# VectorE's order at the seams of a group loop: scans ahead of sums, and two low parts ahead of a scaling

## The chip, the cores and the metric

The kernel runs on the eight NeuronCores of one Trainium2 chip. The work is cut by tokens: six cores share the sample of 2048 tokens, two the prompt of 512, and each core computes 342 tokens of output by itself, without talking to the others. All cores run the same program on other data. The metric is the device time of the slowest core in microseconds; lower is better. A core has five engines that run their own instruction streams and meet at semaphores: TensorE (PE, with its weight loads as PEld), VectorE (DVE), ScalarE (ACT), GpSimd (POOL) and SyncE (SP), which issues DMAs.

## What is computed

An encoder layer on float32: layer norm, one wide projection, a gated linear attention (GLA) in both directions beside a neighbourhood attention, an output projection, a second norm, a gated MLP with a short convolution, a third norm. The part that matters here is the state of the GLA that a core needs from all tokens outside its own 342:

```python
def gla_chunked(q, k, v, log_a):
    b = jnp.cumsum(log_a.reshape(B, H, n, GLA_CHUNK, dk), axis=3)
    ...
    u = jnp.einsum('bhnjd,bhnjv->nbhdv', k_end, v)
    decay = jnp.exp(b_last[:, :, :, 0, :]).transpose(2, 0, 1, 3)
    def step(s, inp):
        d_c, u_c = inp
        return d_c[..., None] * s + u_c, s
    _, s_prev = lax.scan(step, jnp.zeros((B, H, dk, dv), q.dtype), (decay, u))

def gla_mixer(...):
    la_f = jax.nn.log_sigmoid((lr_f @ w_gate_fwd + b_gate_fwd).astype(jnp.float32)) / GLA_TAU
```

Instead of the state itself the kernel sums, over all outside tokens, the decayed key times the normed token row (`kx`), and multiplies that sum by the value weights later. The decay of a token is the exponential of a running sum of gates.

## The kernel before, in words

**Precision.** Every matmul of weight is done in three passes (lines 110 to 112), with each operand split into a high part (a rounded copy, made by ScalarE) and a low part (the difference, made by VectorE or GpSimd).

**Stage one, the groups.** The outside tokens come in NG = 5 groups of 342, each in 3 tiles of 114 rows. For group g TensorE computes the gates into two PSUM banks (2 and 3, for p = 0 and 1). ScalarE turns them into a softplus: `soften_part` for each p (Abs and Relu, lines 656 and 657), then `end_soften` (Exp and Ln, lines 663 and 665). VectorE then runs two scans (L1073), the running sums of gates. Only then may TensorE overwrite these banks with the keys (24 matmuls for each p), since the scans read them. ScalarE and VectorE make decayed keys of them, TensorE turns these and multiplies them with the tokens into banks 4 to 7 (p = 0 in 4 and 5, p = 1 in 6 and 7), and `add_sums(g, p)` on VectorE (L1025 for g = 0, else L1027; two instructions, one for each direction) adds the product into `kx`, which frees the banks.

Beside that, the tiles of the next group are normed (`measure_x`, `level_x` on VectorE, `root_x` on ScalarE, `centre_x` on GpSimd) and turned on TensorE: `turn(T)`, eight transposes (L1390) into the same banks 4 to 7 or 0 and 1. `turn_hi` on ScalarE (L640) and `turn_lo` on VectorE (L1006) take the high and low part out of PSUM. The second tile of a group waits for the sum p = 0 of the group two before, the third tile for p = 1.

**The seam to stage two.** The core's own tokens and their surroundings are seven window tiles, called W0 to W6 here. In the last group their turns stand between the product matmuls: W2, W3 and W4 after the first three quarters, W5 after the last. Their PSUM banks are few: W5's turn needs the low part of W3 taken out, the own low-rank matmuls (L1399, L1400) need that of W4, and the query and key projection needs W5's before its second weight unit and W6's before its third, as those units write the banks of W5 and W6. The finished sums are scaled by the norm's gain, `gain_sums(p)` (L1116), and shifted, `shift_sums(p)` (L1122). Both read `kx` and `gains` from SBUF, while `turn_lo`, `add_sums` and the scans read PSUM and one tile of SBUF.

**Weights** come in units of 128x1024. ScalarE's `split_hi` (L425) and GpSimd's `split_lo` (L432) make their parts. Here units 2 to 5 are the query and key units, called 0 to 3 of that projection: unit 0's `split_hi` stands behind `turn_hi(W2)`, unit 1's behind W3, unit 2's behind W5, unit 3's behind W6, and the next ones behind the copies of the projection's results.

The order on each engine is the order in which the code issues; no scheduler moves anything.

Of the kernel before, what the change touches and what calls it, by code (L numbers as in the profile page):

```python
# [46 lines left out]
NG, GT = 5, 3  # L47
# [67 lines left out]
def encoder(nc, a, y_out):  # L115
    xln_own = nc.dram_tensor("xln_own", (M, D), F32).ap()
    with ExitStack() as ctx:
# [241 lines left out]
        def z_bank(g, p):  # L359

            return PAIR_BANK[p] if g else 6 + p
# [242 lines left out]
        def _(act):  # L604
# [54 lines left out]
            def end_soften(g):  # L659

                sums = er[:, :, 1:GRP + 1]
                act.wait_ge(soft_step, 6 * g + 4)
                act.activation(sums, sums, ACT.Exp, scale=-1.0).then_inc(soft_step, 1)
                act.wait_ge(soft_step, 6 * g + 5)
                act.activation(sums, sums, ACT.Ln, bias=1.0).then_inc(soft_step, 1)
# [26 lines left out]
            for g in range(NG):  # L692
                tiles = next_tiles(g)

                def split_x_hi(t):
                    T = g * GT + t
                    if t == 0:
                        need(act, kx_done, g)
                        act.wait_ge(w_lo, NPAIR)
                        act.wait_ge(key_shifted, 1)  # L700
                    x_is_ready(act, T)
                    act.activation(x_hi[T][0:GR, :], x_tile[T][0:GR, :], ACT.Copy).then_inc(x_split_hi, 1)

                if g < NG - 1:
                    turn_hi(tiles[0])
                if g == 0:
                    root_x(2 * GT - 1)
                split_x_hi(0)
                act.wait_ge(scanned, NPAIR * (g + 1))
                need(act, kd_turned, NPAIR * g)  # L710
                act.activation(zr, er[:, :, 0:GRP], ACT.Exp, scale=-1.0 / TAU).then_inc(d_done, 1)
                act.wait_ge(d_done, g + 1)
                if g < NG - 1:
                    act.activation(er[:, :, 0:1], er[:, :, GRP:GRP + 1], ACT.Identity,
                                   bias=lead[:, g + 1:g + 2], scale=flags[:, 2, g + 1:g + 2]).then_inc(carried, 1)
                split_x_hi(1)
                for T in NORMED_LATE[g - 1][:1] if g else ():
                    root_x(T)
                    scale_x(T)
                if g < NG - 1:  # L720
                    turn_hi(tiles[1])
                    turn_hi(tiles[2])
                split_x_hi(2)
                for T in NORMED_LATE[g - 1][1:] if g else ():
                    root_x(T)
                    scale_x(T)
                def sum_keys(p):
                    act.activation(er[:, p, 1:GRP + 1], zr[:, p, :], ACT.Copy,
                                   accum_out=key_sums[:, p, g:g + 1]).then_inc(kd_summed, 1)

                if g == NG - 1:
                    turn_hi(WINDOWS[0])
                for p in range(NPAIR):
                    cols = slice(p * P, (p + 1) * P)
                    if p == 0:
                        need(act, kx_done, g)
                    elif g < NG - 1:
                        act.wait_ge(carried, g + 1)
                        sum_keys(0)
                        copy_low_rank(g + 1)  # L740
                    act.wait_ge(kd_turned, NPAIR * g + p + 1)
                    act.activation(kd_tok[0][0:GR, :, cols], ps[0:GR, PAIR_BANK[p], 0:GT * P].rearrange("p (t n) -> p t n", t=GT),
                                   ACT.Copy).then_inc(kd_hi, 1)
                if g == NG - 1:
                    turn_hi(WINDOWS[1])
                    sum_keys(0)
                sum_keys(1)
                if g < NG - 1:
                    root_x(NORMED_IN[g][0])
                    soften_part(g + 1, 0)  # L750
                    for T in NORMED_IN[g][1:2]:
                        root_x(T)
                    soften_part(g + 1, 1)
                    for T in NORMED_IN[g][2:3]:
                        root_x(T)
                    end_soften(g + 1)
                    for T in NORMED_IN[g]:
                        if T in X_BY_ACT:
                            scale_x(T)
# [211 lines left out]
        def _(dve):  # L971
# [36 lines left out]
            def split_x_lo(T):  # L1008
# [2 lines left out]
                x = x_tile[T][0:GR, :]  # L1011
                dve.tensor_tensor(x_lo[T][0:GR, :], x, x_hi[T][0:GR, :].bitcast(F32), ALU.subtract).then_inc(x_split_lo, 1)

            def add_sums(g, p):
                dve.wait_ge((kx_half, kx_done)[p], g + 1)
                group = ps[:, 4 + 2 * p:6 + 2 * p, :].rearrange("p b n -> p (b n)")
                if g == 0:
                    dve.wait_ge(w_lo, NPAIR)
                    dve.wait_ge(bg_set, 1)
                else:  # L1020
                    dve.wait_ge(kx_read, 2 * g)
                for d in range(2):
                    part = kx[:, d, p * D:(p + 1) * D]
                    if g == 0:
                        ins = dve.tensor_scalar(part, group, flags[:, d, g:g + 1], None, ALU.mult)  # L1025
                    else:
                        ins = dve.scalar_tensor_tensor(part, group, flags[:, d, g:g + 1], part, ALU.mult, ALU.add)  # L1027
                ins.then_inc(kx_read, 1)
# [35 lines left out]
            dve.tensor_copy(key_shift[:], ps[:, SHIFT_BANK[1], NPAIR * P:NPAIR * (P + 1)]).then_inc(key_shift_set, 1)  # L1064
            for g in range(NG):
                tiles = next_tiles(g)
                dve.wait_ge(soft_step, 6 * (g + 1))
                if g:
                    dve.wait_ge(carried, g)
                else:  # L1070
                    dve.wait_ge(set_done, 3)
                for p in range(NPAIR):
                    dve.tensor_tensor_scan(er[:, p, 1:GRP + 1], ps[:, z_bank(g, p), 0:GRP], er[:, p, 1:GRP + 1], er[:, p, 0:1],  # L1073
                                           ALU.add, ALU.add).then_inc(scanned, 1)
                for T in NORMED_LATE[g - 1] if g else ():
                    measure_x(T)
                if g:
                    add_sums(g - 1, 1)
                else:
                    level_x(GT + 2)  # L1080
                for p in range(NPAIR):
                    if g < NG - 1:
                        for T in (tiles[:1], tiles[1:])[p]:
                            turn_lo(T)
                    elif p == 0:
                        split_x_lo(NREMOTE - GT)
                    if p == 0:
                        dve.wait_ge(d_done, g + 1)
                        dve.wait_ge(key_shift_set, 2)
                    dve.wait_ge(keys_ready, NPAIR * g + p + 1)  # L1090
                    dve.scalar_tensor_tensor(zr[:, p, :], ps[:, PAIR_BANK[p], 0:GRP], key_shift[:, p:p + 1], zr[:, p, :],
                                             ALU.add, ALU.mult).then_inc(kd_done, 1)
                if g == NG - 1:
                    turn_lo(WINDOWS[0])
                for p in range(NPAIR):
                    dve.wait_ge(kd_hi, NPAIR * g + p + 1)
                    cols = slice(p * P, (p + 1) * P)
                    dve.tensor_tensor(kd_tok[1][0:GR, :, cols],
                                      ps[0:GR, PAIR_BANK[p], 0:GT * P].rearrange("p (t n) -> p t n", t=GT),
                                      kd_tok[0][0:GR, :, cols].bitcast(F32), ALU.subtract).then_inc(kd_lo, 1)  # L1100
                if g == NG - 1:
                    turn_lo(WINDOWS[1])
                for T in NORMED_IN[g]:
                    measure_x(T)
                    if T - 1 in X_BY_DVE and T - 1 in NORMED_IN[g]:
                        level_x(T - 1)
                if g == NG - 1:
                    turn_lo(WINDOWS[2])
                add_sums(g, 0)
            whole = kx.rearrange("p d (i n) -> p d i n", i=NPAIR)  # L1110

            def gain_sums(p):
# [5 lines left out]
            def shift_sums(p):  # L1118
                dve.wait_ge(sides_summed, 1)
                for d in range(2):  # L1120
                    dve.wait_ge(kx_gained, 2 * p + d + 1)
                    dve.scalar_tensor_tensor(whole[:, d, p], gains[:, 1, :], side_sums[:, d, p:p + 1], whole[:, d, p],  # L1122
                                             ALU.mult, ALU.add).then_inc(kx_whole, 1)

            gain_sums(0)
            dve.wait_ge(kd_summed, NPAIR * NG)
            for d in range(2):
# [1 line left out]
                                  ALU.mult).then_inc(sides_cut, 1)  # L1129
            dve.wait_ge(sides_cut, 2)  # L1130
            dve.tensor_reduce(side_sums[:], side_parts[:], mybir.AxisListType.X, ALU.add).then_inc(sides_summed, 1)
            turn_lo(WINDOWS[3])
            turn_lo(WINDOWS[4])
            shift_sums(0)
            turn_lo(WINDOWS[5])
            add_sums(NG - 1, 1)
# [855 lines left out]
```

## Time and profile before

| | us |
|---|---|
| median of 3 runs | 716.11 (715.64 to 717.07) |
| the profiled execution | 716.13 |
| its span on the slowest core (core 1) | 714.0 |
| spans of all cores | 710.1 to 714.0 |

| engine of core 1 | busy us | share of the span |
|---|---|---|
| PE | 669.5 | 94% |
| DVE | 353.4 | 49% |
| ACT | 334.1 | 47% |
| POOL | 350.4 | 49% |

The span runs from the first to the last instruction; 2.1 us lie around it. Stage one with its seam takes the first 175 us. In the rows, a number in brackets is the idle time before an instruction and what ended it; "issue" means that the profile shows no waker. PEclk is the granted clock of TensorE as a share of 2.4 GHz; 0.50 is 1.2 GHz. A row with x2 or more merges neighbours of one form; its duration goes from the start of the first to the end of the last.

### The profile page before, as it was taken

How to read it: one execution, taken by the hardware profiler on the slowest of the kernel's cores; microseconds unless marked ns; L12 is line 12 of the kernel's file. 1: busy time of each engine (PE TensorE's matmuls, PEld its weight loads, DVE VectorE, ACT ScalarE, POOL GpSimd, SP SyncE). 2: the span in 40 equal slices, each digit the busy share in tenths (PEclk: the TensorE clock that was granted, in tenths of full speed). 3: DMA queues.
4: the chain of work that ended last, by engine and by line, in shares of the span. 5: the costliest groups of instructions: out<-in, count | busy, mean ns of one | idle time of the engine just before them, and what ended most of it. 6: DMA issues, size and time to landing. Idle time of an engine off the chain costs nothing.

```text
span 714.0 us, 9909 instructions; the slowest of 8 cores (710.1 to 714.0 us)
## 1 busy us (share of the span) xinstructions
PE 669.5 (94%) x3906; PEld 570.7 (80%) x3906; DVE 353.4 (49%) x573; ACT 334.1 (47%) x607; POOL 350.4 (49%) x163
## 2 busy tenths in 40 slices
PE   3999999989999999998989996999999999999995
PEld 2778877868878998775656775999999999877763
DVE  5777895693219200015883238366666666400018
ACT  3757767634262522137775232545555455422210
POOL 1356697747234634212004150477777777755640
PEclk9999999999999999996999998899999999999998
DMA  8943200523422213213741401444344443434302
GB/s 227 246 152 79 78 1 2 168 88 114 143 90 90 88 60 118 88 48 99 228 136 59 140 30 58 149 148 148 126 147 141 143 150 121 142 126 143 119 31 79
DMA packets 25264, 81.13 MB, mean 114 GB/s; under 512 B 3469, under 2 KB 4190, under 8 KB 25218
## 3 DMA queue, kind: packets, MB, share of 16 engines
q1 hardware_dynamic: 24886, 80.21, 35.5%
q8 instruction: 31, 0.51, 0.3%
q10 hardware_dynamic: 332, 0.29, 0.2%
q14 instruction: 15, 0.12, 0.1%
HBM read 76.27 MB, written 2.81 MB: 111 GB/s over the span
## 4 chain that ended last, share of the span: by engine, by line
PE 82%; DVE 8%; ACT 4%; issue 4%; DMA 1%; POOLq 0%; POOL 0%; DVEq 0%; SPq 0%; ACTq 0%
PE ps L110 24%; PE ps L112 23%; PE ps L111 23%; PE ps L1390 2%; DVE stats L973 2%; PE ps L1399 1%; PE ps L1400 1%; ACT big L864 1%; PE ps L1716 1%; PE ps L1649 1%; ACT big L873 1%; PE ps L1424 1%; PE ps L1721 1%; DMA big<-in_x_remote 1%; ACT big L882 1%
## 5 line engine op out<-in xcount | busy, mean ns | idle before, releaser
L432 POOL TENSOR_TENSOR w_split<-w_raw,w_split 128x1024 fp32r<-128x1024 f32 x94 | 229.8, 2449 | 193.6 <-ACT w_split L425 193.6
L425 ACT ACTIVATE w_split<-w_raw 128x1024 fp32r<-128x1024 f32 x94 | 99.1, 1054 | 108.0 <-PE ps L112 105.1
L110 PE MATMUL ps<-mid_r,w_split 128*128 128x344 f32 x352 | 113.7, 323 | 2.8 <-DVE mid_r L1341 2.8
L111 PE MATMUL ps<-mid_r,w_split 128*128 128x344 f32 x352 | 113.2, 322 | 0.0
L112 PE MATMUL ps<-mid_r,w_split 128*128 128x344 f32 x352 | 113.1, 321 | 0.0
L110 PE MATMUL ps<-w_split,big_r 128*128 128x512 f32 (+2 forms) x260 | 103.5, 398 | 2.1 <-POOL w_split L432 1.6
L112 PE MATMUL ps<-w_split,big_r 128*128 128x512 f32 (+2 forms) x260 | 102.4, 394 | 0.0
L111 PE MATMUL ps<-w_split,big_r 128*128 128x512 f32 (+2 forms) x260 | 102.3, 393 | 0.0
L110 PEld LDWEIGHTS ps<-mid_r,w_split 128*128 128x128 f32 x352 | 67.0, 190 | 3.1 <-DVE mid_r L1341 3.1
L111 PEld LDWEIGHTS ps<-mid_r,w_split 128*128 128x128 f32 x352 | 67.0, 190 | 0.0
L112 PEld LDWEIGHTS ps<-mid_r,w_split 128*128 128x128 f32 x352 | 67.0, 190 | 0.0
L110 PEld LDWEIGHTS ps<-w_split,big_r 128*128 128x128 f32 (+2 forms) x260 | 46.1, 177 | 16.7 <-POOL w_split L432 2.0
L112 PEld LDWEIGHTS ps<-w_split,big_r 128*128 128x128 f32 (+2 forms) x260 | 46.0, 177 | 14.4
L111 PEld LDWEIGHTS ps<-w_split,big_r 128*128 128x128 f32 (+2 forms) x260 | 46.1, 177 | 13.6
L1348 DVE SCALAR_TENSOR_TENSOR qk_area<-ps,conv,qk_area 128x342 f32<-128x342 f32 x44 | 25.2, 574 | 63.8 <-ACT qk_area L944 63.8
L1362 DVE TENSOR_TENSOR qk_area<-qk_area 128x342 f32<-128x342 f32 x22 | 54.4, 2471 | 2.4 <-DVE qk_area L1350 0.4
L1294 DVE SCALAR_TENSOR_TENSOR kx_area<-kx_area,ps 128x512 f32<-128x512 f32 (+1 forms) x12 | 8.2, 680 | 86.9 <-PE ps L112 86.7
L112 PE MATMUL ps<-big_r,w_split 128*128 128x344 f32 (+2 forms) x140 | 47.6, 340 | 0.0
L110 PE MATMUL ps<-big_r,w_split 128*128 128x344 f32 (+1 forms) x128 | 42.9, 335 | 0.0
L111 PE MATMUL ps<-big_r,w_split 128*128 128x344 f32 (+1 forms) x128 | 42.9, 335 | 0.0
L1178 DVE COPY mid<-ps 128x512 f32<-128x512 f32 x3 | 1.9, 683 | 80.9 <-PE ps L112 80.9
L432 POOL TENSOR_TENSOR mid_r<-w_raw,mid_r 128x1024 fp32r<-128x1024 f32 x5 | 11.7, 2354 | 60.5 <-ACT mid_r L425 60.5
(212 smaller groups left out, 1308.0 us busy)
## 6 DMA issues: line engine op xcount, KB each, us to landing
w_raw<-in_w_units SPq DMA_DIRECT2D x100, 512.0 KB, 3.3
big<-in_bias SPq DMA_DIRECT2D x24, 304.0 KB, 3.7
big<-in_x_remote SPq DMA_DIRECT2D x9, 448.0 KB
w_split_x<-in_x_window SPq DMA_DIRECT2D x6, 512.0 KB, 12.3
vg_area<-in_x_remote SPq DMA_DIRECT2D x6, 448.0 KB
qk_area<-vg_area SPq DMA_DIRECT2D x4, 344.0 KB, 5.2
gains<-in_ln_g SPq DMA_DIRECT2D x2, 512.0 KB, 5.8
gains<-in_ln_b SPq DMA_DIRECT2D x2, 512.0 KB, 7.0
```

What stands on the lines that cost most here:

```text
L110: pe.matmul(out, lh, rh, start=first, stop=False)
L111: pe.matmul(out, lh, rl, start=False, stop=False)
L112: return pe.matmul(out, ll, rh, start=False, stop=last)
L425: act.activation(w_of(n)[0], raw_of(n), ACT.Copy).then_inc(w_hi, 1)
L432: pool.tensor_tensor(lo, raw_of(n), hi.bitcast(F32), ALU.subtract).then_inc(w_lo, 1)
L864: act.activation(p_of, p_of, ACT.Exp, bias=nmax[0:rows, i:i + 1], scale=-1.0, accum_out=psum_p[0:rows, i:i + 1]).then_inc(p_done, 1)
L873: act.activation(pt[:, n % 4, 0:4, 0:rows], ps[:, 4 + n % 2, :].rearrange("p (k q) -> p k q", k=4)[:, :, 0:rows], ACT.Copy).then_inc(pt_ac ...
L973: dve.bn_stats(stats[0:rows, L % SRING, half, :], tile[:, half * HALF:(half + 1) * HALF]).then_inc(stat_done, 1)
L1294: dve.scalar_tensor_tensor(x1[0:rows, t, cols], x1[0:rows, t, cols], ALPHA, ps[0:rows, banks[t][half], :], ALU.mult, ALU.add).then_inc(add ...
L1348: dve.scalar_tensor_tensor(to, ps[:, j % 8, 0:OWN], conv[:, fc, part, 0:1], to, ALU.mult, ALU.add).then_inc(tap_prev, 1)
L1362: dve.tensor_tensor(prod[:, fc % 2, :], taps[:, 2 * fc % 4, :], taps[:, (2 * fc + 1) % 4, :], ALU.mult).then_inc(prod_done, 1)
L1390: mm = pe.transpose(ps[:, turn_bank(T) + half, k * rows:(k + 1) * rows], x_tile[T][0:rows, kc * P:(kc + 1) * P], ident[0:rows, 0:rows])
```

## The change

Four things are reordered. No instruction is added or removed, and TensorE's, GpSimd's and SyncE's streams stay as they are.

- VectorE, between groups: the two scans of group g + 1 now stand ahead of both `add_sums(g, 0)` and `add_sums(g, 1)`. Before, `add_sums(g, 0)` came first, then the scans, then the measuring of late tiles, then `add_sums(g, 1)`.
- ScalarE, between groups: `end_soften(g + 1)` stands ahead of the root of the last tile of the next group.
- VectorE, at the seam: `turn_lo(W3)` and `turn_lo(W4)` stand ahead of `gain_sums(0)` and the small side sums, instead of behind them.
- The scans are put into a function, `scan_gates`, with the waits as they were.

```diff
@@ ScalarE
                     soften_part(g + 1, 1)
+                    end_soften(g + 1)
                     for T in NORMED_IN[g][2:3]:
                         root_x(T)
-                    end_soften(g + 1)
@@ VectorE
+            def scan_gates(g):
+                dve.wait_ge(soft_step, 6 * (g + 1))
+                if g:
+                    dve.wait_ge(carried, g)
+                else:
+                    dve.wait_ge(set_done, 3)
+                for p in range(NPAIR):
+                    dve.tensor_tensor_scan(er[:, p, 1:GRP + 1], ps[:, z_bank(g, p), 0:GRP], er[:, p, 1:GRP + 1], er[:, p, 0:1],
+                                           ALU.add, ALU.add).then_inc(scanned, 1)
...
             for g in range(NG):
                 tiles = next_tiles(g)
...
+                if g == 0:
+                    scan_gates(g)
                 else:
...
+                    add_sums(g - 1, 0)
                 for T in NORMED_LATE[g - 1] if g else ():
                     measure_x(T)
                 if g:
                     add_sums(g - 1, 1)
...
-                if g == NG - 1:
-                    turn_lo(WINDOWS[2])
-                add_sums(g, 0)
+                if g < NG - 1:
+                    scan_gates(g + 1)
+            turn_lo(WINDOWS[2])
+            add_sums(NG - 1, 0)
...
+            turn_lo(WINDOWS[3])
+            turn_lo(WINDOWS[4])
             gain_sums(0)
...
             dve.tensor_reduce(side_sums[:], side_parts[:], mybir.AxisListType.X, ALU.add).then_inc(sides_summed, 1)
-            turn_lo(WINDOWS[3])
-            turn_lo(WINDOWS[4])
             shift_sums(0)
```

The line numbers of the changed kernel are others: the scans are L1021, `add_sums` L1035 and L1037, `gain_sums` L1123, `shift_sums` L1129. VectorE at the seam from group 2 to group 3, before:

```order
L997 TENSOR_SCALAR vg_area<-vg_area,agg,rstd 114x1024
L1027 SCALAR_TENSOR_TENSOR kx_area<-ps,early,kx_area 128x1024 x2
L1073 SCALAR_TENSOR_TENSOR mid<-ps,mid 128x342 x2
L973 BN_STATS stats<-w_split_x 128x6 x2
L978 BN_AGGR agg<-stats 128x2
```

The same place in the changed kernel:

```order
L997 TENSOR_SCALAR vg_area<-vg_area,agg,rstd 114x1024
L1021 SCALAR_TENSOR_TENSOR mid<-ps,mid 128x342 x2
L1037 SCALAR_TENSOR_TENSOR kx_area<-ps,early,kx_area 128x1024 x2
L973 BN_STATS stats<-w_split_x 128x6 x2
L978 BN_AGGR agg<-stats 128x2
```

The scans (`mid<-ps,mid`) and the sums of p = 0 (`kx_area`) have changed places; what stands behind them is the same. VectorE at the seam to stage two, before, from the low parts of W1 and W2 (`x4`, two halves each) on:

```order
L1006 TENSOR_TENSOR big_r<-ps,big_r 128x4x128 x4
L1027 SCALAR_TENSOR_TENSOR kx_area<-ps,early,kx_area 128x1024 x2
L1116 TENSOR_TENSOR kx_area<-kx_area,gains 128x1024 x2
L1128 TENSOR_TENSOR side_parts<-key_sums,early 128x10 x2
L1131 TENSOR_REDUCE side_sums<-side_parts 128x4
L1006 TENSOR_TENSOR big_r<-ps,big_r 128x4x128 x4
L1122 SCALAR_TENSOR_TENSOR kx_area<-gains,side_sums,kx_area 128x1024 x2
L1006 TENSOR_TENSOR big_r<-ps,big_r 128x4x128 x2
L1027 SCALAR_TENSOR_TENSOR kx_area<-ps,early,kx_area 128x1024 x2
L1116 TENSOR_TENSOR kx_area<-kx_area,gains 128x1024 x2
L1006 TENSOR_TENSOR big_r<-ps,big_r 128x4x56 x2
L1122 SCALAR_TENSOR_TENSOR kx_area<-gains,side_sums,kx_area 128x1024 x2
```

And in the changed kernel:

```order
L1006 TENSOR_TENSOR big_r<-ps,big_r 128x4x128 x4
L1037 SCALAR_TENSOR_TENSOR kx_area<-ps,early,kx_area 128x1024 x2
L1006 TENSOR_TENSOR big_r<-ps,big_r 128x4x128 x4
L1123 TENSOR_TENSOR kx_area<-kx_area,gains 128x1024 x2
L1137 TENSOR_TENSOR side_parts<-key_sums,early 128x10 x2
L1140 TENSOR_REDUCE side_sums<-side_parts 128x4
L1129 SCALAR_TENSOR_TENSOR kx_area<-gains,side_sums,kx_area 128x1024 x2
L1006 TENSOR_TENSOR big_r<-ps,big_r 128x4x128 x2
L1037 SCALAR_TENSOR_TENSOR kx_area<-ps,early,kx_area 128x1024 x2
L1123 TENSOR_TENSOR kx_area<-kx_area,gains 128x1024 x2
L1006 TENSOR_TENSOR big_r<-ps,big_r 128x4x56 x2
L1129 SCALAR_TENSOR_TENSOR kx_area<-gains,side_sums,kx_area 128x1024 x2
```

The four halves of W3 and W4 have moved up past `gain_sums(0)` and the side sums; the low parts of W5 and W6 have kept their places behind `shift_sums(0)` and `gain_sums(1)`.

## Rows read from the trace of the kernel before

**Rows 1.** The page's first part: busy time and share of TensorE.

```profile
PE 669.5 (94%) x3906; PEld 570.7 (80%) x3906; DVE 353.4 (49%) x573; ACT 334.1 (47%) x607; POOL 350.4 (49%) x163
```

**Rows 2.** Timeline of TensorE, core 1: start us, us, instruction, [idle before].

```profile
82.36 0.97 PE L1390 MATMUL ps<-ident,big 114*128 114x114 f32 x8 [0.39 <-issue]
...
102.33 0.42 PE L110 MATMUL ps<-big_r,mid_r 128*128 128x342 f32 x1 [0.98 <-DVE mid L1073]
...
108.36 0.97 PE L1390 MATMUL ps<-ident,vg_area 114*128 114x114 f32 x8 [1.21 <-issue]
...
148.32 0.40 PE L112 MATMUL ps<-big_r,w_split 114*128 114x512 f32 x1
151.00 1.17 PE L1390 MATMUL ps<-ident,w_split_x 128*128 128x128 f32 x8 [2.28 <-DVE big_r L1006]
152.70 0.37 PE L1399 MATMUL ps<-big_r,mid_r 128*64 128x344 f32 x1 [0.53 <-DVE big_r L1006]
...
160.65 0.70 PE L1390 MATMUL ps<-ident,w_split_x 56*128 56x56 f32 x8
...
165.17 0.32 PE L110 MATMUL ps<-big_r,w_split 128*128 128x344 f32 x1
```

**Rows 3.** Timeline of VectorE from group 2 to group 3.

```profile
97.60 1.46 DVE L997 TENSOR_SCALAR vg_area<-vg_area,agg,rstd 114x1024 f32<-114x1024 f32 x1
98.98 2.46 DVE L1027 SCALAR_TENSOR_TENSOR kx_area<-ps,early,kx_area 128x1024 f32<-128x1024 f32 x2
101.36 1.74 DVE L1073 TENSOR_TENSOR_SCAN mid<-ps,mid 128x342 f32<-128x342 f32 x2
...
105.83 2.43 DVE L1027 SCALAR_TENSOR_TENSOR kx_area<-ps,early,kx_area 128x1024 f32<-128x1024 f32 x2
```

**Rows 4.** Timeline of ScalarE at the same place.

```profile
95.11 0.51 ACT L657 ACTIVATE ps<-ps,bg_neg 128x342 f32<-128x342 f32 x1
...
98.94 0.78 ACT L665 ACTIVATE mid<-mid 128x684 f32<-128x684 f32 x1
```

**Rows 5.** Timeline of VectorE at the seam to stage two.

```profile
142.81 2.48 DVE L1027 SCALAR_TENSOR_TENSOR kx_area<-ps,early,kx_area 128x1024 f32<-128x1024 f32 x2 [0.62 <-PE ps L112]
145.32 4.57 DVE L1116 TENSOR_TENSOR kx_area<-kx_area,gains 128x1024 f32<-128x1024 f32 x2
...
150.18 2.47 DVE L1006 TENSOR_TENSOR big_r<-ps,big_r 128x512 fp32r<-128x512 f32 x4
152.57 2.47 DVE L1122 SCALAR_TENSOR_TENSOR kx_area<-gains,side_sums,kx_area 128x1024 f32<-128x1024 f32 x2
...
158.66 2.36 DVE L1116 TENSOR_TENSOR kx_area<-kx_area,gains 128x1024 f32<-128x1024 f32 x2
161.53 0.69 DVE L1006 TENSOR_TENSOR big_r<-ps,big_r 128x224 fp32r<-128x224 f32 x2 [0.52 <-ACT big_r L640]
```

**Rows 6.** Timeline of GpSimd at the same place: low parts of weight units.

```profile
142.39 2.41 POOL L432 TENSOR_TENSOR w_split<-w_raw,w_split 128x1024 fp32r<-128x1024 f32 x1 [1.33 <-ACT w_split L425]
145.36 3.44 POOL L432 TENSOR_TENSOR w_split<-w_raw,w_split 128x1024 fp32r<-128x1024 f32 x1 [0.56 <-ACT w_split L425]
153.83 3.47 POOL L432 TENSOR_TENSOR w_split<-w_raw,w_split 128x1024 fp32r<-128x1024 f32 x1 [5.02 <-ACT w_split L425]
```

**Rows 7.** Timeline of ScalarE at the same place.

```profile
146.22 1.09 ACT L640 ACTIVATE big_r<-ps 128x512 fp32r<-128x512 f32 x2 [0.94 <-PE ps L1390]
151.67 1.14 ACT L640 ACTIVATE big_r<-ps 128x512 fp32r<-128x512 f32 x2 [4.36 <-PE ps L1390]
152.70 1.05 ACT L425 ACTIVATE w_split<-w_raw 128x1024 fp32r<-128x1024 f32 x1
```

**Rows 8.** Windows by stretch, core 1: stretch, us, busy PE, PEld, DVE, ACT, POOL, PEclk, DMA, GB/s.

```profile
105.00:113.00 8.00, 6.79 (x50) 6.57 (x49) 6.95 (x12) 7.11 (x16) 4.78 (x3) 1.00 0.00 1
...
151.00:157.00 6.00, 5.46 (x26) 4.28 (x27) 6.00 (x8) 2.08 (x3) 3.17 (x1) 0.72 0.08 34
```

**Rows 9.** The same stretch on core 3.

```profile
151.00:157.00 6.00, 5.05 (x33) 4.39 (x34) 6.00 (x9) 2.53 (x4) 2.77 (x1) 1.00 0.13 52
```

More of the change, by code:

```diff
@@ L1066, in _ @@
                 tiles = next_tiles(g)
-                dve.wait_ge(soft_step, 6 * (g + 1))
-                if g:
-                    dve.wait_ge(carried, g)
-                else:
[L1071 to L1074, printed above, removed]
+                if g == 0:
+                    scan_gates(g)
+                else:
+                    add_sums(g - 1, 0)
                 for T in NORMED_LATE[g - 1] if g else ():
```

## The prediction

> **What bounds the kernel now.** I read the page first: TensorE is busy for 94% of the span [rows 1], so a change counts only by the time for which TensorE stands still or runs at a low clock. The change touches stage one and its seam, so I next read TensorE's timeline there for its stops. There are four places. Before 82.36 it stands for 0.39, before 102.33 for 0.98 (ended by a scan), before 108.36 for 1.21 (no waker is shown), and after the last product matmul for 2.28 and 0.53, both ended by a low part, L1006 [rows 2]. Then I read VectorE, GpSimd and ScalarE beside these stops, and last the granted clock: on core 1 it is 0.72 from 151 to 157, on core 3 in the same stretch 1.00, and 1.00 on core 1 from 105 to 113 [rows 8, 9]. The low stretch can be seen in TensorE's own rows too. From 152.70 to 160.65 it does 16 own low-rank matmuls and the 24 of query-key unit 0, in 7.95; from 160.65 to 165.17 it does W6's turn (about 0.6) and the 24 of unit 1, in 4.52, so 0.163 each [rows 2]. At that pace 40 take 6.5: the clock cost 7.95 - 6.5 = 1.45 there, and by the windows 6.00 x 0.28 = 1.68.
>
> **Part 1: scans ahead of the sums.** From group 2 to 3, VectorE goes from a level that starts at 97.60 to the sums of p = 0 (98.98, 2.46), the scans (101.36, 1.74), two measures, and the sums of p = 1, which end at 105.83 + 2.43 = 108.26 [rows 3]. TensorE's third turn starts at 108.36: that is the unnamed waker, since this turn needs the sums of p = 1. In the new order the first scan starts at 98.98 and not at 101.36, provided that the softplus is done. It is: its Ln ends at 99.72 now because the last tile's root stands ahead of Exp and Ln, but with that root behind, Exp and Ln (0.79 + 0.78, the second from the row at 98.94) follow the Relu that ends at 95.62, so they end at about 97.2 [rows 4]. The 0.98 before 102.33 goes. But scans, sums and measures together take as long as before, so the sums of p = 1 still end at 108.26 and the turn still starts at 108.36. TensorE only waits there for 1.21 + 0.8 to 1.0, thus 2.0 to 2.2 in one piece. Gain: 0.0. What is late next is the sums of p = 1, which the change does not shorten.
>
> The price of one stop in place of two is the clock. Bounds: 0, as the stop of 1.21 left the clock at 1.00 [rows 8], and 1.68, as 2.28 and 0.53 did on core 1; on core 3 the same two cost nothing [rows 9]. A stop of 2.0 to 2.2 lies between, nearer to the second. I take half, **0.8**, as the slowest of eight cores counts and it is likely to be among those that lose.
>
> At the other seams TensorE stands for 0.39 at most [rows 2], so no more can be won. There VectorE may reach the scan before Ln is done and wait for it; the shift is of the same size, and I take 0 with bounds of -0.4 and +0.4. The moved root of the last tile is later by the 1.57 of Exp and Ln at most; its tile is turned third in the next group, several us on.
>
> **Part 2: low parts ahead of the scaling.** I follow the four engines from VectorE's sums at 142.81 (two at a spacing of 1.2, so to 145.2) [rows 5].
>
> VectorE: the low part of W3 from 145.2 (four halves take 2.47, so 1.2 for two) to 146.4. W4's high part ends at 146.22 + 1.09 = 147.31 [rows 7], so W4's low part ends at about 148.05. TensorE: its last product matmul starts at 148.32, the next may start at 148.55. W5's turn needs W3's low part, long there; the low-rank matmuls need W4's, there at 148.05. **Both stops, 2.28 and 0.53, and the low clock behind them go.** W5's turn (0.8) and 40 matmuls (6.5) bring the end of unit 0 to 155.85 instead of 160.65: 4.8 earlier.
>
> That is not yet a gain, because unit 1 needs W5's low part, and unit 2 needs W6's. These stand on VectorE behind everything that was there before. So the question is when VectorE gets there, and there GpSimd comes in. At 145.32 two scalings L1116 take 4.57, at 158.66 two take 2.36 [rows 5]. Beside the first pair GpSimd runs a weight's low part, started 0.04 later; it takes 3.44 instead of the 2.41 of the one at 142.39, which ran beside sums that read PSUM [rows 6]. So the two engines hold each other up: GpSimd waits for the first scaling, ends at 148.80, and the second scaling ends at 149.89, 1.09 after it. GpSimd's row at 153.83 (3.47) shows the same with the second L1122. So a pair costs 4.6 when GpSimd comes in its middle.
>
> Now the new times. `gain_sums(0)` from 148.05: GpSimd's unit 1 is not held up any more and ends at 145.36 + 2.41 = 147.8, so the pair takes 2.36, to 150.4. Side sums 0.3 (149.89 to 150.18): 150.7. `shift_sums(0)`: unit 2's high part follows W5's turn. That turn starts at 148.55, its high part 0.67 later as at 151.00 and 151.67, takes 1.14, then L425 1.05 [rows 2, 7], so GpSimd starts unit 2 at 151.4, in the middle of the pair: 4.6, to 155.3. W5's low part 1.2: 156.5. TensorE waits for it for some 0.1 to 0.3, then does unit 1 to 160.5. `add_sums(4, 1)` 2.45: 159.0. `gain_sums(1)`: unit 3's high part follows W6's turn at 155.85 by 0.5 and takes 0.6 and 1.05, so GpSimd runs unit 3 from 158.0 to 160.4, with the next unit queued behind it. The first scaling waits for 160.4 + 1.09 = 161.5, GpSimd's next goes 2.41 to 163.9, the second scaling ends at 165.0. W6's low part, 0.69: **165.2 to 165.7**. Unit 2 starts then, against 165.17 now [rows 2]. So of the 4.8 all is given back: I take **+0.2**, with bounds below.
>
> In SBUF — State Buffer, section "Who interferes with whom", the Trainium skill has this as a rule: a VectorE instruction with two SBUF inputs and a GpSimd one that reads SBUF use one shared read port, and the one that issues first keeps it to its end. The trace agrees with it (3.44 beside 2.41). By it, issue order alone would set the scaling at 159.0: GpSimd first gives 165.0; VectorE first gives 159.0 + 4.6 = 163.6, and W6 at 164.3.
>
> In exchange TensorE stands from 160.5 to about 165.4, 4.9 in one piece, longer than any stop of [rows 2]. The clock price behind it is at least what 2.28 and 0.53 cost on core 1, 1.45 to 1.68. Before, that price was paid ahead of 160.65; it lies in the 165.17. Now it comes behind it, so it is new. I take **1.6**; the bounds are 0 (core 3) and 3.2 (twice, should it stay low for as long again).
>
> **Sum.** 716.13 + 0.0 + 0.8 + 0.2 + 1.6 = 718.7. The profiled execution is at 716.13, the median at 716.11, so nothing has to be carried over. Behind 165 TensorE has few stops and I see nothing that would take a delay back.
>
> **Rivals.**
> *No change.* The stops are moved, not lost, and the clock falls where it fell before: no loss at 108, and behind the long stop only part of 1.6, since a part of the low stretch can lie inside the stop. 716.1 + 0.2 + 0 to 1.1 = 716.3 to 717.4. For it: core 3 loses nothing. Against it: the stop of 4.9 is twice 2.28.
>
> *Faster.* W6's low part comes early enough. The place is `gain_sums(1)` on VectorE at 159.0, the price its 5.9 (159.0 to 165.0), and what decides is whether GpSimd is at a weight unit between 159.0 and 161.4. If not, the pair takes 2.36, W6's low part is out at 162.1, and unit 2 starts 3.0 earlier than now: 713.1 if the clock holds, as the stop is then 1.6. If GpSimd stays away from `shift_sums(0)` too, another 2.1 goes, there is no stop at all, and it is 711.5. Against it: GpSimd's unit 3 follows TensorE's turn of W6 by 2.1, so an earlier TensorE brings GpSimd earlier, onto the scalings. It would have to come 1 us later than worked out.
>
> *Slower still.* Both clock losses in full, 1.68 and 3.2: 716.1 + 0.2 + 1.7 + 3.2 = 721.2.
>
> **How the numbers follow.** Forecast (the gain given back, one clock loss for the long stop, part of one for the other): 0.53, own range 717.6 to 720.4. No change: 0.24. Faster: 0.15. Slower still: 0.08. The range leaves out most of the faster case and the slowest: 714.9 to 720.5. Within 0.2%, 1.43 us, about what a measurement of this kernel can tell from no change, is 714.7 to 717.5: 0.24. Faster 0.14, slower 0.62.
>
> **What would show it.** Right: no stop before 102, one of about 2 before the turn at 108.4; no stop at 148.7; a stop of 4 to 5 before the first matmul of query-key unit 2, ended by L1006; `gain_sums(1)` at 5 to 6 instead of 2.36, with GpSimd's L432 beside it; PEclk under 1 behind 165. Wrong: unit 2 starting before 163, or `gain_sums(1)` at 2.4; then the gain stands and the time is 711 to 714. If unit 2 starts at 165 and PEclk stays at 1.00, the step that failed is the clock.

## Result: 4.2 us slower, and the profile after

| | before | after |
|---|---|---|
| median on one chip, us | 716.59 (715.64 to 717.1, 4 runs) | 720.79 (720.6 to 720.9, 4 runs) |
| profiled execution, us | 716.13 | 720.9 |
| its span, core 1 (the slowest in both), us | 714.0 | 718.8 |

The ratio is 1.0053, with a 95% interval of 1.004 to 1.0066: slower, as forecast, by 4.2 us where 2.6 were forecast. The time lies 0.3 above the top of the range, 720.5. All four executions agree: the slowest of the eight cores spans 718.6 to 718.8 us in each, though it is not always the same core.

In many executions of the experiments e1 to e8 below, some cores were granted a clock of about 0.81 for long stretches (in e5 to e8 in part before 175 us too), so these kernels are compared by two stages at the start of the program, and by whole times only where an execution was free of such long stretches.

The page's first part, after. TensorE is busy for 2.6 us more than in [rows 1], with as many matmuls:

```profile
PE 672.1 (94%) x3906; PEld 574.5 (80%) x3906; DVE 355.4 (49%) x573; ACT 334.2 (46%) x607; POOL 349.4 (49%) x163
```

More busy time for the same matmuls points to a lower clock. TensorE's timeline of core 1, after, answers [rows 2]. The columns are start, duration, instruction, and in brackets the idle time with what ended it:

```profile
30.29 0.43 PE L110 MATMUL ps<-big_r,mid_r 128*128 128x342 f32 x1
...
82.62 0.58 PE L1397 MATMUL ps<-ident,big 114*128 114x114 f32 x4 [0.75 <-issue]
...
108.27 1.66 PE L1397 MATMUL ps<-ident,vg_area 114*128 114x114 f32 x8 [2.08 <-issue]
...
138.95 0.47 PE L110 MATMUL ps<-big_r,mid_r 114*128 114x512 f32 x1 [0.95 <-issue]
...
158.16 0.42 PE L110 MATMUL ps<-big_r,w_split 128*128 128x344 f32 x1 [0.15 <-DVE big_r L1006]
...
166.86 0.65 PE L110 MATMUL ps<-big_r,w_split 128*128 128x344 f32 x1 [4.67 <-DVE big_r L1006]
...
176.54 0.50 PE L110 MATMUL ps<-w_split,big_r 128*128 128x512 f32 x1 [0.55 <-ACT vg_area L779]
```

Four of these rows are landmarks that every kernel of this study has: the first matmul of the keys (30.29), the first product matmul of the last group (138.95), the first matmul of query-key unit 2 (166.86), and the first matmul of the values (176.54). In before, three of them are these rows of core 1; unit 2 stands at 165.17 [rows 2]:

```profile
30.39 0.43 PE L110 MATMUL ps<-big_r,mid_r 128*128 128x342 f32 x1
...
137.47 0.47 PE L110 MATMUL ps<-big_r,mid_r 114*128 114x512 f32 x1 [0.95 <-issue]
...
173.46 0.50 PE L110 MATMUL ps<-w_split,big_r 128*128 128x512 f32 x1 [0.55 <-ACT vg_area L779]
```

I call the stretch from the keys to the last group's products the **groups** and the one from there to the values the **seam**. On core 1 the groups take 107.08 before and 108.66 after, the seam 35.99 and 37.59. So 1.6 us are lost in each. Up to the values that makes 173.46 to 176.54, 3.1; the spans differ by 4.8, so 1.7 more come later.

Windows of core 1, after, behind the two long stops; the columns are those of [rows 8], PEclk third from the end:

```profile
108.00:113.00 5.00, 4.73 (x23) 4.76 (x24) 3.89 (x8) 3.91 (x10) 1.54 (x2) 0.66 0.00 0
...
164.00:176.00 12.00, 9.13 (x48) 8.86 (x48) 6.71 (x5) 1.41 (x2) 6.68 (x3) 0.86 0.17 55
```

The same stretches of core 1, before, the second from before's unit 2 on:

```profile
108.00:113.00 5.00, 4.63 (x33) 4.64 (x34) 3.98 (x8) 4.24 (x9) 1.95 (x1) 1.00 0.00 0
...
165.00:177.00 12.00, 11.45 (x66) 10.43 (x65) 1.76 (x1) 4.22 (x6) 11.11 (x5) 1.00 0.46 135
```

In the first, 33 matmuls have become 23 in about the same busy time: the granted clock has gone from 1.00 to 0.66, which is a stretch at 1.2 GHz among 2.4. In the second, the stop of 4.67 is in the window and the clock has fallen by its end: the matmul behind it takes 0.65, against 0.32 in before, where no stop is ahead of it [rows 2].

### The profile page after: what moved, and what is told of

It is laid out like the page before. It is cut to its first block, busy times and chain, and to the rows that moved or that the text cites. A ratio compares the mean times of both kernels' runs of the same rounds, so it can differ in the third digit from the quotient of the medians.

```text
span 718.8 us, 9909 instructions; the slowest of 8 cores (715.4 to 718.8 us)
## 1 busy us (share of the span) xinstructions
PE 672.1 (94%) x3906; PEld 574.5 (80%) x3906; DVE 355.4 (49%) x573; ACT 334.2 (46%) x607; POOL 349.4 (49%) x163
## 4 chain that ended last, share of the span: by engine, by line
PE 82%; DVE 7%; issue 4%; ACT 4%; DMA 1%; POOLq 0%; POOL 0%; DVEq 0%; SPq 0%; ACTq 0%
PE ps L110 24%; PE ps L112 23%; PE ps L111 23%; PE ps L1397 2%; DVE stats L973 1%; ACT big L864 1%; PE ps L1723 1%; PE ps L1431 1%; PE ps L1406 1%; PE ps L1656 1%; PE ps L1407 1%; ACT big L873 1%; ACT big L882 1%; PE ps L1728 1%; DMA big<-in_x_remote 1%
## 5 line engine op out<-in xcount | busy, mean ns | idle before, releaser
L110 PEld LDWEIGHTS ps<-mid_r,w_split 128*128 128x128 f32 x352 | 67.9, 193 | 3.1 <-DVE mid_r L1348 3.1
L111 PEld LDWEIGHTS ps<-mid_r,w_split 128*128 128x128 f32 x352 | 67.9, 193 | 0.0
L112 PEld LDWEIGHTS ps<-mid_r,w_split 128*128 128x128 f32 x352 | 67.9, 193 | 0.0
```

The source lines that it names most:

```text
L110: pe.matmul(out, lh, rh, start=first, stop=False)
L111: pe.matmul(out, lh, rl, start=False, stop=False)
L112: return pe.matmul(out, ll, rh, start=False, stop=last)
```

## The experiments

What they were to tell apart: (theory) the change moves stops together and each of the two new long ones makes the clock fall, and the W6 stop exists because GpSimd's weight units and the scalings of the sums hold each other up; (rivals) the price is standing time, or something outside TensorE. The kernels e1 to e8 are judged by their groups and seam, e9 and e10 by whole times as well. e9 is the kernel of e7 and e10 that of e6. Where the table names a clock of 0.81, the core had it inside that stage.

| kernel | groups, us | seam, us |
|---|---|---|
| before | 107.0 to 107.1 | 34.5 to 36.0 |
| after | 108.6 to 108.7 | 37.6 to 38.1 |
| e1_groups_only | 108.6 to 108.7 | 35.3 to 35.8 |
| e2_low_parts_only | 107.1 | 38.2 to 38.8 |
| e3_gpsimd_held | 108.6 to 108.7; 107.1 on cores 1 and 6 | 32.9 to 33.0 |
| e4_filler | 107.1 | 38.1 to 38.8 |
| e5_w6_first | 108.6 to 108.7; 107.1 on cores 2, 3, 7; 109.2, 108.9 on cores 4, 5 (clock 0.81) | 31.4 on cores 0 to 3 |
| e6_w6_first_old_groups, cores 0 to 3 | 107.1; 107.4, 107.6 on cores 2, 3 (clock 0.81) | 31.4 |
| e7_both, cores 0 to 3 | 105.9; 106.3, 106.5 on cores 2, 3 (clock 0.81) | 31.4 |
| e8_root_first | 110.9 to 111.0; 109.4 on cores 5, 6; 115.0 on core 0 | 37.8 to 39.0 |
| e9_both_again | 105.9 | 31.3 to 31.4 |
| e10_seam_again | 107.1 | 31.3 to 31.4 |

**Part 1 alone.** The changed kernel with the low parts put back:

```diff
-            turn_lo(WINDOWS[3])
-            turn_lo(WINDOWS[4])
             gain_sums(0)
...
+            turn_lo(WINDOWS[3])
+            turn_lo(WINDOWS[4])
             shift_sums(0)
```

> Only the scans ahead of the sums (with ScalarE's moved Exp and Ln); the low parts of W3 and W4 stay behind the scaling. Theory: the two stops of 0.98 and 1.21 between group 2 and group 3 become one of 2.0 to 2.1, the granted clock falls behind it on every core, and TensorE reaches the last group's products 1.5 us later than before although it stands still no longer; 716.6 + 1.5 = 718.1 (717.5 to 718.8). Rival (the clock there costs nothing, all of the loss is at the seam to stage two): 716.6 (716.2 to 717.1).

TensorE stood for 2.03 to 2.09 in one piece before the turn, on core 1 as below, and the window behind it reads 0.66 as in the full change:

```profile
107.08 1.30 PE L1397 MATMUL ps<-ident,vg_area 114*128 114x114 f32 x8 [2.04 <-issue]
```

```profile
107.00:112.00 5.00, 4.92 (x25) 4.95 (x26) 3.70 (x7) 4.29 (x9) 2.01 (x1) 0.66 0.00 0
```

The groups take 1.5 to 1.6 more than before on all eight cores. Standing is no longer than the 0.98 + 1.21 of [rows 2]. Part 1 by itself wins nothing and pays one fall of the clock.

**Part 2 alone.** The kernel before, with `turn_lo(WINDOWS[3])` and `turn_lo(WINDOWS[4])` moved ahead of `gain_sums(0)`.

> Only the low parts of W3 and W4 ahead of the scaling; the groups as before. Theory: no stop at 148.7, but one of 4.7 before query-key unit 2, gain_sums(1) at 5 to 6 us beside GpSimd, and a low clock behind; 716.6 + 0.2 + 1.5 = 718.3 (717.6 to 719.0). Rival (the loss of the changed kernel is all in the groups, and the seam wins what it removes, 2.28 + 0.53 + 1.45): 712.3.

The stops at 148 are gone, one of 4.64 stands before unit 2 (timeline of core 1), and behind it the clock is low (window of core 1):

```profile
164.28 0.66 PE L110 MATMUL ps<-big_r,w_split 128*128 128x344 f32 x1 [4.64 <-DVE big_r L1006]
```

```profile
164.00:176.00 12.00, 11.18 (x53) 10.72 (x54) 4.12 (x3) 2.81 (x4) 4.48 (x3) 0.79 0.12 38
```

The seam goes to 38.2 to 38.8, 2.4 to 4.3 more than before on each core, and more than in the full change: here the clock stays low for longer (0.79 over 12 us, against 0.86). One execution of e2 can be compared by its whole time: 717.53, against 714.9 to 716.74 for before on the same chip. The rival's gain is refuted.

**GpSimd held back for one pair of scalings.** One wait is added to the changed kernel, ahead of GpSimd's fourth query-key unit:

```diff
             for n in range(U_QK, U_QK + SLOTS):
+                if n == U_QK + 3:
+                    pool.wait_ge(kx_gained, 2 * NPAIR)
                 split_lo(pool, n)
```

> The changed kernel, but GpSimd's low part of query-key unit 3 waits until gain_sums(1) is done, so an additional wait and nothing else. Theory (VectorE and GpSimd hold each other up): gain_sums(1) takes 2.4 instead of 5.7, the stop before unit 2 falls from 4.67 to about 1.4, no low clock behind it; 720.8 - 3.3 - 1.4 = 716.1 (715.5 to 717.6). Rival (VectorE is late by its own work, GpSimd has no part in it): the stop stays at 4.7 and the time at 720.8 or above, as unit 3 comes later.

VectorE's `gain_sums(1)`, the low part of W6 behind it, and GpSimd's row; first the timeline of after, core 1:

```profile
159.43 9.01 POOL L432 TENSOR_TENSOR w_split<-w_raw,w_split 128x1024 fp32r<-128x1024 f32 x3 [3.60 <-ACT w_split L425]
...
160.52 5.68 DVE L1123 TENSOR_TENSOR kx_area<-kx_area,gains 128x1024 f32<-128x1024 f32 x2
166.13 0.67 DVE L1006 TENSOR_TENSOR big_r<-ps,big_r 128x224 fp32r<-128x224 f32 x2
```

And the same with GpSimd held back, core 3, with TensorE's stop before unit 2 and the window from it on:

```profile
161.29 2.36 DVE L1125 TENSOR_TENSOR kx_area<-kx_area,gains 128x1024 f32<-128x1024 f32 x2
163.56 0.68 DVE L1008 TENSOR_TENSOR big_r<-ps,big_r 128x224 fp32r<-128x224 f32 x2
...
163.73 9.04 POOL L432 TENSOR_TENSOR w_split<-w_raw,w_split 128x1024 fp32r<-128x1024 f32 x3 [7.15 <-DVE kx_area L1125]
...
164.30 0.42 PE L110 MATMUL ps<-big_r,w_split 128*128 128x344 f32 x1 [1.34 <-DVE big_r L1008]
```

```profile
164.00:173.00 9.00, 8.15 (x49) 7.84 (x50) 6.54 (x3) 2.66 (x5) 9.00 (x4) 1.00 0.37 117
```

GpSimd waits for 7.15 instead of 3.60, the pair takes 2.36 instead of 5.68, the stop is 1.34 instead of 4.67, and the clock stays at 1.00. The seam is 32.9 to 33.0: a wait that is added makes it 4.6 to 5.2 shorter, core by core. So the two engines do hold each other up, and that is what gave back most of the 4.8 by which unit 0 was to end earlier: on core 1 unit 2 now starts 24.58 behind the last group's first product matmul, against 27.91 in after and 27.70 in before.

This kernel also shows the clock at the other stop by itself. Cores 1 and 2 stand before the turn for nearly the same time, 2.08 and 2.05; the row and the window behind it, core 1 and then core 2:

```profile
108.43 0.97 PE L1399 MATMUL ps<-ident,vg_area 114*128 114x114 f32 x8 [2.08 <-issue]
```

```profile
108.00:113.00 5.00, 4.57 (x32) 4.60 (x33) 4.05 (x8) 4.37 (x10) 2.12 (x2) 1.00 0.00 0
```

```profile
106.54 1.75 PE L1399 MATMUL ps<-ident,vg_area 114*128 114x114 f32 x8 [2.05 <-issue]
```

```profile
106.00:111.00 5.00, 4.46 (x22) 4.49 (x23) 4.16 (x8) 3.84 (x10) 1.48 (x2) 0.66 0.00 0
```

Core 1 keeps the clock and its groups take 107.1, as before the change; core 2 loses it and takes 108.7. All of part 1's loss is the clock.

**The stop filled with useless matmuls.** Ahead of the turn at 108, the changed kernel gets 12 matmuls whose result is not used:

```diff
+                            if g == 3 and T == tiles[2]:
+                                pe.wait_ge(scanned, NPAIR * g + 2)
+                                wf = unit(1)
+                                for i in range(FILL):
+                                    pe.matmul(ps[:, PAIR_BANK[1], 0:GRP], by_kc(wf, 0)[0], pair_of(xt, 0)[0], start=True, stop=True)
```

> The changed kernel, with 12 matmuls of 342 columns added before the third turn of group 3's tiles (into a bank that the keys overwrite), 1.9 us of useless work inside the stop of 2.08. Theory (the stop costs the clock): the clock stays at 1.00 behind it, and TensorE reaches the last group's products 1.4 to 1.5 earlier than in the changed kernel: 720.8 - 1.4 = 719.4 (718.9 to 720.0). Rival (the delay there has another cause, as a later scan, sum or turn): 720.8 or a little more.

TensorE, core 2, with the window:

```profile
104.52 2.14 PE L1489 MATMUL ps<-big_r,mid_r 128*128 128x342 f32 x12
106.83 0.39 PE L1398 MATMUL ps<-ident,vg_area 114*128 114x114 f32 x2 [0.17 <-issue]
```

```profile
106.00:111.00 5.00, 4.83 (x35) 4.58 (x34) 4.44 (x8) 4.36 (x11) 2.16 (x2) 1.00 0.00 0
```

The turn starts no sooner, yet the groups take 107.1 on all eight cores. Work that computes nothing wins 1.5 us, so the price was the clock and not the waiting. By whole times, four executions took 717.5 to 718.05, a ratio of 1.0026 (1.0009 to 1.0043) to before on the same chip: slower than before, as the long seam is still there, but by 1.9 us where 2.8 were expected. The full change has 1.0053 (1.004 to 1.0066) on another chip; the two intervals overlap slightly, so the groups are the better evidence. Some of the seam's loss is made up later: core 1 of e4 is 2.2 behind before's core 1 at the values and 0.5 at the end.

**W6's low part ahead of `gain_sums(1)`.** In the changed kernel:

```diff
             add_sums(NG - 1, 1)
-            gain_sums(1)
             turn_lo(WINDOWS[6])
+            gain_sums(1)
```

> The changed kernel with one more exchange: the low part of W6 ahead of gain_sums(1). Theory: it is out at about 161.2 in the changed kernel's time, before unit 1 ends at 162.2, so the stop of 4.67 and the low clock behind it go. From the last group's first product to the first value matmul 31.6 (changed kernel 37.6 to 38.1, before 34.5 to 36.0); the stop at 108 and its clock stay (108.6 from the first keys to the last group's products). Against before: +1.5 - 4.3 = -2.8 us. Rival (the scaling and shifting of the sums, now later, hold up the value stage instead): a new stop of some us before the sums are turned, time as the changed kernel's.

No stop is left before unit 2, and the seam is 31.4, on core 1 6.2 less than after. VectorE, core 1:

```profile
161.73 0.68 DVE L1006 TENSOR_TENSOR big_r<-ps,big_r 128x224 fp32r<-128x224 f32 x2
162.32 5.25 DVE L1123 TENSOR_TENSOR kx_area<-kx_area,gains 128x1024 f32<-128x1024 f32 x2
167.50 6.75 DVE L1129 SCALAR_TENSOR_TENSOR kx_area<-gains,side_sums,kx_area 128x1024 f32<-128x1024 f32 x2
```

The scalings are as slow as ever, 5.25 and 6.75; only now TensorE does not wait behind them. In the groups this kernel repeats the split of e3: cores 2, 3 and 7 kept the clock behind a stop of 2.03 to 2.04 and took 107.1.

**The same with the old order of the groups.** The kernel before with the moves of e2 and e5:

> The kernel before with only the seam mended: low parts of W3 and W4 ahead of gain_sums(0), that of W6 ahead of gain_sums(1). Theory: 107.1 from the first keys to the last group's products as before, then 31.6 to the first value matmul: -4.3 us against before. Rival (as for the exchange alone): no gain, a stop before the sums are turned.

Groups 107.1 on cores 0 and 1, seam 31.4 on cores 0 to 3: the two halves of the change are independent of each other.

**One measure behind the sums of p = 1.** e5, and between groups only the first late tile is measured ahead of these sums:

```diff
-                for T in NORMED_LATE[g - 1] if g else ():
+                for T in NORMED_LATE[g - 1][:1] if g else ():
                     measure_x(T)
                 if g:
                     add_sums(g - 1, 1)
...
+                for T in NORMED_LATE[g - 1][1:] if g else ():
+                    measure_x(T)
```

> The changed kernel with the low part of W6 ahead of gain_sums(1), and in the groups add_sums(g - 1, 1) behind the first late tile instead of behind the last. Theory: the sums of p = 1 end 1.4 earlier, the stop at 108 shrinks from 2.05 to 0.7 or less, that at 82 goes, no low clock; 105.0 to 106.0 from the first keys to the last group's products, 31.6 from there to the value matmuls: -5.5 us against before (-4.8 to -6.4). Rival (the second late tile, measured later, holds up ScalarE and so the turns): a new stop of 1 us or more before the low-rank matmuls of group 4, and no more than -4.3.

Groups 105.9: 1.2 less than before and 2.8 less than after. What is left is one stop of 1.5 near 105, where 0.7 or less was expected, and the clock stays at 1.00 there (row and window of core 1 of e9, the same kernel again):

```profile
105.06 0.97 PE L1399 MATMUL ps<-ident,vg_area 114*128 114x114 f32 x8 [1.50 <-issue]
```

```profile
100.00:112.00 12.00, 10.50 (x73) 9.48 (x73) 11.04 (x18) 10.64 (x22) 9.71 (x5) 1.00 0.00 1
```

So part 1 can win in its stage, once the thing that is late next, these sums, moves too.

**ScalarE's order back.** The changed kernel, with `end_soften(g + 1)` behind the last tile's root again:

> The changed kernel with ScalarE as before: the root of the last tile ahead of Exp and Ln. Theory: the scan then waits for Ln, so VectorE's row is later by 0.8 at group 3 and by 1.1 at group 2; the stops grow from 0.75 to 1.9 (near 82) and from 2.05 to 2.8 or less (near 108); 109.5 to 111 from the first keys to the last group's products against 108.6; about +1.5 us against the changed kernel. Rival (ScalarE's exchange has no part): 108.6.

Stops of 1.87 near 85 and of 2.12 to 2.16 near 110; groups 110.9, and 109.4 where the clock held. The early softplus is worth 2.3 in the changed order: without it the scans wait for Ln (L665), as the prediction's condition said. VectorE, core 1:

```profile
101.72 1.75 DVE L1021 TENSOR_TENSOR_SCAN mid<-ps,mid 128x342 f32<-128x342 f32 x2 [0.71 <-ACT mid L665]
```

Core 0 is an outlier at 115.0. There the clock had fallen behind the stop of 1.87 already (0.66 from 84 to 89; the other seven kept 1.00), and its next stop was 3.45.

**The two kernels that were to beat before, by whole times.**

> The same kernel as in the run called both, for its whole time where the chip lets it run undisturbed. Theory: the stages show 105.9 and 31.4, against 107.1 and 34.5 to 36.0 before, so 1.2 + 4.3 = 5.5 us less than before (4.0 to 6.2), ratio 0.992. Rival (the time won in the first 175 us is lost further on): no difference beyond 1.4 us.

> The same kernel as in the run with only the seam mended, for its whole time. Theory: 31.4 against 34.5 to 36.0 before, 3.1 to 4.6 us less than before, ratio 0.994 to 0.996. Rival (lost further on): no difference beyond 1.4 us.

On one chip with before at 716.12: e9 takes 709.82, ratio 0.9917 (0.9903 to 0.9931), and e10 takes 710.35, ratio 0.9927 (0.9911 to 0.9943). By these ratios they beat before by 5.9 and 5.2 us on the same chip, and so the changed kernel too, whose ratio is 1.0053. On core 1 the seam's 31.4 is 4.6 less than before's 36.0, and from the values to the end it takes about 539 in both instead of 540.5. For e10, 5.2 is a little more than the 3.1 to 4.6 that were expected, which counted nothing behind the values; the interval reaches down to 4.1. The two kernels cannot be told apart by whole times: the 1.2 that e9 wins in the groups shows only in its stage.

## Why the prediction was right in direction and short in size

- **Part 1, gain 0.0: right.** The 0.98 is gone and the turn starts at 108.27 (108.36 before). The single stop was put at 2.0 to 2.2 and is 2.08. Timeline of core 1, after: ScalarE's Ln (L665) answers [rows 4], VectorE's rows [rows 3]:

```profile
96.73 0.78 ACT L665 ACTIVATE mid<-mid 128x684 f32<-128x684 f32 x1
...
98.89 1.74 DVE L1021 TENSOR_TENSOR_SCAN mid<-ps,mid 128x342 f32<-128x342 f32 x2
100.55 2.44 DVE L1037 SCALAR_TENSOR_TENSOR kx_area<-ps,early,kx_area 128x1024 f32<-128x1024 f32 x2
...
105.74 2.43 DVE L1037 SCALAR_TENSOR_TENSOR kx_area<-ps,early,kx_area 128x1024 f32<-128x1024 f32 x2
```

  Scans 2.5 earlier, the sums of p = 1 as late as ever (they end at 108.17).
- **Part 1, clock 0.8: the step that failed.** I took half of the bound of 1.68, "as the slowest of eight cores counts and it is likely to be among those that lose". But half a loss is what no core can have: each fell or did not. In the profiled execution all eight fell, and their groups took 1.5 to 1.7 more. If the slowest is likely among the losers, the whole 1.5 was the term. That is 0.7 of what the forecast was short, which is 1.6 by the medians and 2.2 by the profiled executions.
- **The seam at 82: right.** The stop went from 0.39 to 0.75, inside the ±0.4, and costs nothing: core 1 of e3, with this stop and a kept clock, has before's 107.1.
- **Part 2, the stops and the two pairs: right.** 2.28 and 0.53 are gone, W5's low part is late by 0.15 (0.1 to 0.3 was said). `shift_sums(0)` takes 4.61 (4.6) and `gain_sums(1)` 5.68 (6.0; the 5.9 under "Faster" is a slip for it). GpSimd's unit at 159.43 was first; the pair of scalings that follows at 160.52 takes 5.68 instead of 2.36. By the rule of the Trainium skill, SBUF — State Buffer, section "Who interferes with whom", a VectorE instruction with two SBUF inputs and a GpSimd one that reads SBUF contend for a shared port, and whichever issued first keeps it to its end. The trace agrees: of the three units in GpSimd's row the first took 2.41, and the next, issued while a scaling ran, 3.32.
- **Part 2, +0.2 at unit 2: right.** It starts at 166.86 against 165.17, which is 1.69. Of that, 1.48 had been lost by 138.95, so the seam adds 0.21. The stop is 4.67, put at 4.9.
- **The clock behind the long stop, 1.6: right in size.** From unit 2 to the values takes 9.68 instead of 8.29, so 1.39 on core 1, and 1.4 to 1.95 on the eight cores. On cores 2 and 3, which had kept the clock at 151, the seam lost 3.3 to 3.7. "Core 3 loses nothing" was held up for a rival; it was no sign that a longer stop would spare it.
- **No term behind 165: failed, by 1.7 on core 1.** The prediction saw "nothing that would take a delay back" there and put nothing else there either. Three of the terms make 1.5 + 0.2 + 1.4 = 3.1; the profiled execution lost 4.8. A window of core 1 in a later stage, before and then after:

```profile
459.00:475.00 16.00, 16.00 (x104) 16.00 (x104) 9.64 (x11) 8.93 (x14) 11.60 (x7) 1.00 0.42 135
```

```profile
459.00:475.00 16.00, 16.00 (x93) 16.00 (x92) 8.90 (x9) 7.36 (x13) 11.25 (x6) 0.83 0.40 131
```

  TensorE never stands in either, but was granted 0.83 and did 93 matmuls instead of 104. The 11 that are missing, at 16.00 / 104 = 0.154 each, are 1.7: the place of the loss is this stretch. Counted at the same matmul, after is 3.0 behind before at 459 and 4.7 at 475. In before, cores 2 to 7 show such a stretch and cores 0 and 1 do not; after, all eight do. In e9 and e10 no core shows one from 445 to 699, and in e2 and e4, with seams as long as after's, six of eight cores do not. So a long seam alone does not bring it. After's core 1 itself spans 714.1 to 718.8 in the four executions, so it is not slow each time. What brings the stretch was not tested; the cause of 1.7 of the 4.8 stays open. That no delay is taken back does not hold in general either: core 1 of e4 made up 1.7 behind the values.
- **"There are four places": one was passed over.** In before TensorE also stands for 0.95 ahead of 137.47. That stop is 0.95 after the change too, so nothing hangs on it.

Of the rivals, "slower still" (both losses in full, 721.2) came nearest to the time, at a chance of 0.08. That was luck: it had the first loss nearly right (1.7 against 1.5 to 1.7 measured) and the second, 3.2, too high for every core (1.4 to 1.95), and on core 1 the late stretch made up the difference.

## What to carry to other kernels

Before stops are moved, add up what stands next to each other afterwards: the same standing time in one piece can cost a fall of the clock that it did not cost in two, and at the stop of 2 us here that price was paid whole or not at all. When an operand is made early, follow the next ones in the same queue. Here the whole gain sat behind `gain_sums(1)`, and moving one low part ahead of it made the seam 6.2 us shorter than in the changed kernel, and 4.6 shorter than before, on core 1.

## What the runs showed of the hardware that was not expected

- The same stop need not have the same effect: behind 2.03 to 2.09 us the clock fell on all eight cores of after and e1, and not on two of e3 and three of e5. In these four kernels the groups took 107.1 or 108.6 to 108.7, nothing between, but for two cores of e5 with a clock of 0.81 later in that stage. Behind 1.87 in e8 it fell on one core of eight, and behind 1.50 to 1.56 in e7 and e9 on none of sixteen.
- How long the clock stays low differs. Behind stops of 4.64 to 4.67 it read 0.86 over 12 us on core 1 of after, and 0.79 over 12 us in e2, whose clock had not fallen at 108; e4 had not lost it there either and has the same long seams as e2, as have the two cores of e8 that kept it (38.9 and 39.0, the others 37.8 to 38.2). Why is open.
- Two scalings and GpSimd's weight units took turns: by their times, each engine's next instruction waited for the other's last. The scaling pair cost from 2.36 to 5.68, and three weight units took 9.01 where one alone takes 2.41 [rows 6].
- The clock of 0.81 came to two cores at a time: in before to cores 2 and 3 for 15.1 us from 453, to 4 and 5 for 7.4 from 456, to 6 and 7 for 6.2 from 458, and not to 0 and 1.
